# Tables, expert 0 and modulation columns in a two-block transformer kernel: other places in the order of work

### What is the reference?

```python
def first_block(...):                       # DEPTH = 2 layers
    cos, sin = rope_tables(positions)
    for l in range(DEPTH):
        h = layer_norm(ALPHA * h + 0.5 * swiglu(h, ffn1...), ln1...)
        mix = hybrid_mixer(h, cos, sin, w_in[l], ...)   # proj = h @ w_in; delta rule, conv, latent attention
        h = layer_norm(ALPHA * h + mix, ln2...)
        h = layer_norm(ALPHA * h + 0.5 * swiglu(h, ffn2...), ln3...)

def ada_params(c, w, b):                    # the modulation of the second block, four of them
    mod = silu(c) @ w + b                   # 1024 x 3072
    shift, scale, gate = split(mod, 3)

def second_block(x, c, ...):                # layer 0: short conv, swiglu; layer 1: dilated attention, experts
    for i in range(2):
        x = x + gate * mixer(rms_norm_2(x, g) * (1 + scale) + shift)
        x = x + gate * channel(rms_norm_2(x, g) * (1 + scale) + shift)

def moe_swiglu(h, ...):                     # 8 experts, the 2 largest of each token
    top_val, top_idx = top_k(h @ w_router, 2)
    gates = sum(one_hot(top_idx, 8) * softmax(top_val)[..., None])
    out = sum(gates[..., e:e+1] * swiglu_2(h, w_gate[e], w_up[e], w_down[e]) for e in range(8))
```

### What does the change do?

- SyncE fetches the first two weight tiles of expert 0 after the last panel's use and ahead of the plan; the plan's first item is made expert 0 by counting at least one item for it. ScalarE splits these tiles before it waits for the plan, VectorE one of them behind the router's exponential and the other behind the first pick.
- GpSimd makes `ident` first and signals it; TensorE waits for the other constants only ahead of the mixer. The angle tables are computed in each layer's mixer, the band masks in the second block, and GpSimd's work for the mixers stands ahead of its part of the masks.
- At the head of the mixer, TensorE transposes token tile 0, makes 8 of the 24 modulation columns, transposes the parameters, and projects the first panel one token tile at a time; the filler products (`spin`) of this place are gone. The other 16 modulation columns are made behind the lora products.

```diff
@@ -534,6 +534,12 @@
                     ffn_loads(by_k(a["ffn_w_gate_2"][0]), by_k(a["ffn_w_up_2"][0]), by_k(a["ffn_w_down_2"][0]), DEPTH * FFN_LAYER)
+            first = [a[name][0, 0:1].rearrange("o (k p) n -> p (o k) n", p=P) for name in ("moe_w_gate_2", "moe_w_up_2")]
+            c = slice(E_START[0], E_START[0] + E_WIDTH)
+            sp.wait_ge(panel_used, 2 + DEPTH * MIX_USES + len(SECOND_PANELS))
+            sp.dma_start(expert_tile("g0"), first[0][:, :, c]).then_inc(expert_in[E_SLOT["g0"]], 16)
+            sp.wait_ge(grow_done, 4)
+            sp.dma_start(expert_tile("u0"), first[1][:, :, c]).then_inc(expert_in[E_SLOT["u0"]], 16)
             sp.wait_ge(plan_ready, 1)
@@ -552,9 +558,6 @@
-            first = expert(0)
-            sp.dma_start(expert_tile("g0"), first[0][:, :, E_START[0]:E_START[0] + E_WIDTH]).then_inc(expert_in[E_SLOT["g0"]], 16)
-            sp.dma_start(expert_tile("u0"), first[1][:, :, E_START[0]:E_START[0] + E_WIDTH]).then_inc(expert_in[E_SLOT["u0"]], 16)
             with sp.Fori(0, last_item) as i:
@@ -581,14 +584,14 @@
-            for tile, value in ((ident, 0.0), (ones, 1.0), (causal, 0.0), (prefix, 1.0), (strict, 1.0), (same, 1.0),
-                                (in_chunk, 0.0), (level, 1.0)):
+            nc.gpsimd.memset(ident[:], 0.0)
+            keep(ident[:], ALU.not_equal, [[-1, P]], 0, 1, 1.0)
+            pool.drain().then_inc(const_ready, 1)
+            for tile, value in ((ones, 1.0), (causal, 0.0), (prefix, 1.0), (strict, 1.0), (same, 1.0), (in_chunk, 0.0), (level, 1.0)):
                 nc.gpsimd.memset(tile[:], value)
                 nc.gpsimd.memset(small[:, 160 + j:161 + j], float(np.float32(10000.0) ** np.float32(-j / HALF)))
-            keep(ident[:], ALU.not_equal, [[-1, P]], 0, 1, 1.0)
-            pool.drain().then_inc(const_ready, 1)
             keep(causal[:], ALU.is_ge, [[-1, P]], 0, 1, MASKED)
@@ -615,6 +618,20 @@
+            with pool.Fori(0, DEPTH) as l:
...
@@ -622,20 +639,6 @@
             pool.drain().then_inc(setup_done, 1)
-            with pool.Fori(0, DEPTH) as l:
...
@@ -801,20 +804,17 @@
-        def mod_pe(pe, m):
+        def mod_pe(pe, m, columns, blocks=range(24)):
             pe.wait_ge(mod_summed, m + 1)
-            for b in range(24):
-                last = mm(banks[:, 0, b:b + 1], mod_sum[:, b * P:(b + 1) * P], ones[:, 0:1], start=True, stop=True)
-            last.then_inc(mod_col_done, 1)
-        def turn_h(pe, done, mod=None, fill=0):
-            for t in range(TT):
-                if t == 1 and mod is not None:
-                    spin(5, 1)
-                    mod_pe(pe, mod)
-                elif t == 1 and fill:
+            for i, b in enumerate(blocks):
+                last = mm(columns[:, i:i + 1], mod_sum[:, b * P:(b + 1) * P], ones[:, 0:1], start=True, stop=True)
+            return last
+        def turn_h(pe, done, fill=0):
+            for t in range(TT):
+                if t == 1 and fill:
                     spin(5, fill)
@@ -933,21 +933,20 @@
-        def mod_act(act, m):
+        def mod_act(act, m, columns):
             act.wait_ge(mod_col_done, m + 1)
-            act_fn(mod_col[:, bass.ds(m * 24, 24)], banks[:, 0, 0:24], ACT.Copy)
-        def std_act(act, m, eps):
-            for t in range(TT):
+            act_fn(mod_col[:, bass.ds(m * 24, columns.shape[1])], columns, ACT.Copy)
+        def std_act(act, m, eps, tiles=range(TT)):
+            for t in tiles:
                 act.wait_ge(var_ready, m * TT - TT + t + 1)
-        def ht_act(act, before):
-            for i in range(4):
-                t, half = i // 2, i % 2
-                act.wait_ge(turned, before + i + 1)
+        def ht_act(act, before, t):
+            for half in range(2):
+                act.wait_ge(turned, before + 2 * t + half + 1)
                 act_fn(HT[:, 4 * half:4 * half + 4, t * P:(t + 1) * P],
-                       banks[:, (6, 4)[t] + half, :].rearrange("p (b c) -> p b c", b=4), ACT.Copy).then_inc(ht_ready, 1)
+                       banks[:, (6, 0)[t] + half, :].rearrange("p (b c) -> p b c", b=4), ACT.Copy).then_inc(ht_ready, 1)
@@ -1120,14 +1119,39 @@
+            def turn_tile(t, bank):
+                pe.wait_ge(norm_done, l * 6 + 2 + t + 1)
+                for half in range(2):
+                    for j in range(4):
+                        b = 4 * half + j
+                        last = turn(banks[:, bank + half, j * P:(j + 1) * P], H[:, t, b * P:(b + 1) * P])
+                    last.then_inc(turned, 1)
+            def project_tile(tile, j, t):
+                for half in range(2):
+                    c = (2 * j + half) * P
+                    for k in range(KD):
+                        last = mm(banks[:, 4 + j, half * SEQ + t * P:half * SEQ + (t + 1) * P], tile[:, k, c:c + P],
+                                  HT[:, k, t * P:(t + 1) * P], start=k == 0, stop=k == KD - 1)
+                return last
+            turn_tile(0, 6)
+            mod_pe(pe, l * 2, banks[:, 5, 256:264], range(16, 24))
             pe.wait_ge(param_in, l * 208 + 208)
+            turn(banks[:, 5, 0:ROWS], rows[0:ROWS, 0, :])
+            turn(banks[:, 5, P:P + TAPS * CB], rows[0:TAPS * CB, 1, :]).then_inc(param_turned, 1)
+            first_panel = v3(panel_ready(0), 0, KD, PANEL)
+            pe.wait_ge(ht_ready, l * 4 + 2)
+            project_tile(first_panel, 0, 0)
+            turn_tile(1, 0)
+            pe.wait_ge(param_ready, l + 1)
+            project_tile(first_panel, 1, 0)
             pe.wait_ge(ht_ready, l * 4 + 4)
-            turn(banks[:, 7, 0:ROWS], rows[0:ROWS, 0, :])
-            turn(banks[:, 7, P:P + TAPS * CB], rows[0:TAPS * CB, 1, :]).then_inc(param_turned, 1)
-            for use in range(3):
+            project_tile(first_panel, 0, 1).then_inc(pair_done, 1)
+            project_tile(first_panel, 1, 1).then_inc(pair_done, 1)
+            pe.drain().then_inc(panel_used, 1)
+            for use in range(1, 3):
                 projection(use, 2 * use)
-                if use == 0:
-                    pe.wait_ge(param_ready, l + 1)
             for use in range(2):
@@ -1155,6 +1179,8 @@
             pe.drain().then_inc(panel_used, 1)
+            pe.wait_ge(pair_taken, l * 23 + 10)
+            mod_pe(pe, l * 2, banks[:, 5, 0:16], range(16)).then_inc(mod_col_done, 1)
@@ -1399,6 +1425,12 @@
+        def param_act(act, l):
+            act.wait_ge(param_turned, l + 1)
+            act_fn(pcol[:, 0:ROWS], banks[:, 5, 0:ROWS], ACT.Copy)
+            act_fn(mod_col[:, bass.ds(l * 48 + 16, 8)], banks[:, 5, 256:264], ACT.Copy)
+            act_fn(dwcol[:, 0:TAPS * CB], banks[:, 5, P:P + TAPS * CB], ACT.Copy).then_inc(param_ready, 1)
         def mixer_act(act, l):
@@ -1414,9 +1446,9 @@
-            act.wait_ge(param_turned, l + 1)
-            copy(pcol[:, 0:ROWS], banks[:, 7, 0:ROWS])
-            copy(dwcol[:, 0:TAPS * CB], banks[:, 7, P:P + TAPS * CB]).then_inc(param_ready, 1)
+            act.wait_ge(rope_ready, 2 * l + 1)
+            act_fn(sine.rearrange("p s t c -> p (s t c)"), arena[:, 0:P], ACT.Sin)
+            act_fn(cosine.rearrange("p s t c -> p (s t c)"), arena[:, P:2 * P], ACT.Sin)
             for i in range(6):
@@ -1443,6 +1475,7 @@
             last.then_inc(lora_taken, 1)
+            mod_act(act, l * 2, banks[:, 5, 0:16])
@@ -1566,6 +1599,28 @@
+            dve.wait_ge(const_ready, 2)
+            angle, other, turns = arena[:, 0:P], arena[:, P:2 * P], arena[:, 2 * P:3 * P]
+            for i in range(2 * TT):
+                ts(angle[:, i * HALF:(i + 1) * HALF], inv_freq, small[:, 320 + i:321 + i], None, ALU.mult)
+            dve.drain()
+            ts(turns, angle, float(1 / TWO_PI), None, ALU.mult)
+            dve.drain()
+            ts(turns, turns, ROUND, None, ALU.add)
+            dve.drain()
+            ts(turns, turns, ROUND, None, ALU.subtract)
+            for part_ in (PI_A, PI_B, PI_C):
+                dve.drain()
+                stt(angle, turns, -part_, angle, ALU.mult, ALU.add)
+            dve.drain()
+            ts(other, angle, float(np.pi / 2), None, ALU.add)
+            dve.drain()
+            ts(turns, other, float(np.pi), -TWO_PI, ALU.is_gt, ALU.mult)
+            dve.drain()
+            tt(other, other, turns, ALU.add)
+            dve.drain()
+            ts(arena[:, 0:2 * P], arena[:, 0:2 * P], PI_SAFE, -PI_SAFE, ALU.min, ALU.max)
+            dve.drain().then_inc(rope_ready, 2)
             nc.vector.memset(raw[:, :, 0:4], 0.0)
@@ -1820,23 +1875,20 @@
             pe.wait_ge(pos_ready, 1)
-            turn(banks[:, 0, 0:P], rows[:, 0, :])
-            turn(banks[:, 0, P:P + 32], rows[0:32, 1, :])
-            turn(banks[:, 0, 160:164], small[0:2 * TT, 192:192 + P]).then_inc(setup_turned, 1)
-            pe.wait_ge(col_ready, 1)
-            pe.wait_ge(const_ready, 2)
+            turn(banks[:, 3, 0:P], rows[:, 0, :])
+            turn(banks[:, 3, P:P + 32], rows[0:32, 1, :])
```

(56 more changed lines are left out.)

### Where does the old version spend its time?

How to read it: one execution, slowest core, us unless ns; L and a number is a source line. 1 busy time by engine, 2 the same in 40 slices (tenths; PEclk the granted TensorE clock), 3 DMA queues, 4 the chain that set the end, 5 groups by cost and what they waited for, 6 DMA issues and landing times.

```text
span 3185.7 us, 41716 instructions
## 1 busy us (share of the span) xinstructions
PE 3006.7 (94%) x15954; PEld 2473.2 (78%) x15954; DVE 1887.4 (59%) x2376; ACT 1358.8 (43%) x1556; POOL 47.6 (1%) x93
## 2 busy tenths in 40 slices
PE   6999998999999999899999999987999999999998
PEld 6987786589899868766997599454877877787776
DVE  6663733277676364325770354154877788778877
ACT  4431311144444122213441254133666766676665
POOL 2000010000000000000000000000000000000000
PEclk9999999999999999989999999998999999999999
DMA  7754321377577232117763365323988998899886
GB/s 253 244 180 146 118 105 55 106 264 240 200 261 243 105 139 106 55 53 238 238 210 106 125 199 171 117 75 107 373 308 304 346 335 311 314 344 343 308 317 224
DMA packets 373337, 659.67 MB, mean 207 GB/s; under 512 B 9034, under 2 KB 195256, under 8 KB 373240
## 3 DMA queue, kind: packets, MB, share of 16 engines
q1 hardware_dynamic: 373240, 658.31, 59.0%
HBM read 657.23 MB, written 1.05 MB: 207 GB/s over the span
## 4 chain that ended last, share of the span: by engine, by line
PE 78%; DVE 7%; issue 5%; ACT 3%; DVEq 2%; DMA 2%; PEld 2%; PEldq 1%; ACTq 0%; SPq 0%
PE banks L649 16%; PE banks L650 16%; PE banks L651 16%; PE banks L1109 10%; PE banks L1874 3%; PE banks L1906 3%; PE banks L1266 2%; PE banks L645 2%; DVE ffn_arena L974 1%; DVE mod_sum L967 1%; PE banks L722 1%; PE banks L1149 1%; PE banks L794 1%; DVE expert_rest L1035 1%; PE banks L808 1%
## 5 line engine op out<-in xcount | busy, mean ns | idle before, releaser
L649 PE MATMUL banks<-ffn_arena 128*128 128x256 f32 (+1 forms) x3460 | 1168.4, 338 | 65.6 <-DVE expert_rest L1035 33.0
L651 PE MATMUL banks<-ffn_arena 128*128 128x256 f32 (+1 forms) x3460 | 1151.0, 333 | 0.0
L649 PEld LDWEIGHTS banks<-ffn_arena 128*128 128x128 f32 x3460 | 662.6, 191 | 141.1 <-issue 42.0
L1035 DVE TENSOR_TENSOR expert_rest<-expert_raw,ffn_arena 128x2048 fp32r<-128x2048 f32 (+1 forms) x306 | 648.1, 2163 | 117.2 <-ACT ffn_arena L896 112.7
L651 PEld LDWEIGHTS banks<-ffn_arena 128*128 128x128 f32 x3460 | 662.3, 191 | 69.2
L650 PE MATMUL banks<-ffn_arena 128*128 128x256 f32 (+1 forms) x2200 | 673.5, 306 | 0.0
L896 ACT ACTIVATE ffn_arena<-expert_raw 128x2048 fp32r<-128x2048 f32 (+1 forms) x306 | 538.4, 1810 | 259.9 <-PE banks L651 111.6
L650 PE MATMUL banks<-expert_rest,ffn_arena 128*128 128x512 f32 (+1 forms) x1224 | 467.1, 382 | 0.0
L650 PEld LDWEIGHTS banks<-ffn_arena 128*128 128x128 f32 x2200 | 424.3, 193 | 17.4 <-issue 0.5
L1109 PE MATMUL banks<-HT,panel 128*128 128x256 f32 x1408 | 311.9, 383 | 2.7 <-issue 2.7
L1109 PEld LDWEIGHTS banks<-HT,panel 128*128 128x128 f32 x1408 | 268.4, 192 | 42.1 <-issue 5.9
(11 more groups left out here) (396 smaller groups left out, 2726.6 us busy)
## 6 DMA issues: line engine op xcount, KB each, us to landing
expert_raw<-in_moe_w_gate_dram SPq DMA_DIRECT2D x45, 2048.0 KB, 7.9
expert_raw<-in_moe_w_up_dram SPq DMA_DIRECT2D x45, 2048.0 KB, 7.9
expert_raw<-in_moe_w_down_dram SPq DMA_DIRECT2D x45, 2048.0 KB, 7.8
gate_w<-in_ffn_w_gate_dram SPq DMA_DIRECT2D x55, 1024.0 KB, 5.4
up_w<-in_ffn_w_up_dram SPq DMA_DIRECT2D x55, 1024.0 KB, 5.4
down_w<-in_ffn_w_down_dram SPq DMA_DIRECT2D x55, 1024.0 KB, 5.4
mod_unit<-in_mod_w_dram SPq DMA_DIRECT2D x48, 1024.0 KB, 5.2
panel<-in_w_in_dram SPq DMA_DIRECT2D x24, 2048.0 KB, 7.9
```

What stands on the lines that cost most here:

```text
L649: mm(out, w[0], x[0], start=start, stop=False)
L651: return mm(out, w[1], x[0], start=False, stop=stop)
L1035: last = tt(rest[:, half, :], tile[:, half, :], high[:, half, :].bitcast(F32), ALU.subtract)
```

### How long did it take before?

| | |
|---|---|
| time, median of 3 | 3188.7 us (3179.16 to 3189.58) |
| the profiled execution: its time, its span | 3187.59 us, 3185.7 us |
| busy share: PE, PEld, DVE, ACT, POOL | 94%, 78%, 59%, 43%, 1% |
| mean granted TensorE clock | 0.977 |
| chain that ended last: PE, DVE, ACT | 78%, 7%, 3% |
| mean weight load of the projections (PEld L1109) | 192 ns |
| DMA rate over the span | 207 GB/s |

### Did it help?

Change in run time: -0.48%.

| | before | after |
|---|---|---|
| time, median of 10 each | 3182.28 us (3178.24 to 3189.58) | 3170.79 us (3158.80 to 3175.27) |
| ratio after to before | | 0.9952, 95% interval 0.9938 to 0.9966 |
| the profiled execution: time, span | 3187.59, 3185.7 us | 3173.36, 3171.5 us |
| mean granted TensorE clock in it | 0.977 | 0.974 |

By the recorded ratio the change makes the kernel 0.48% faster, which is 15.3 us of 3182 (10.8 to 19.7 by the interval). The ratio is not the quotient of the two medians, which lie 11.5 us apart. The profiled pair differs by 14.2 us. The forecast was 3170 us, a gain of 18 us counted from the 3188.7 us of the first three executions of before.

A forecast was written before the change was run, and what follows sets the result against it. TensorE, busy 94% of the span, was taken as the bound, so only its idle places pay: -10.5 (start) - 4.4 (mixers, 2.2 per layer) - 3.3 (router) = -18 us, or 3170 us, range 3160 to 3181.

The forecast's parts named there:

- Start: Ahead of the first gate split: angle tables move into the mixer, split begins at 10.5 us instead of 21.12, saving 10.5 us.
- Mixer heads: Head of each layer's mixer, tile-0 transposes through first panel: shrinks from 27.6 to about 22 us.
- the strongest rival: First panel: half-width matmuls bound by weight loads at 0.19 us cost 8 us more per layer; slower overall had chance 0.03.
- 0.119 for going by columns: First panel in the mixer head: us per half-width matmul if columns set its cost; 0.137 if like the transposes, 0.128 taken.
- Behind the lora products: Each mixer, after lora: 32 modulation matmuls (4.9 us) come back, 1.5 us of idle time takes some, +3.4 us.
- Router: Router to first expert matmul: early fetch of expert 0 nets -1.3 us, perhaps 2 more; 3.3 us in the sum.
- the delay: Routing arithmetic: one expert-0 split, two halves or 4.5 us, stands inside it, so routing ends some 4 us later.
- the 2 us more from later splits: Experts after the router: splits of the next units no longer queue, perhaps 2 us saved.

The follow-up runs named there:

- run 48: Not a run label: in "the six kernels run 48 of them", run is a verb and 48 counts one-column matmuls; no time or ratio belongs to it.

### Why was the prediction right in its total, and which steps missed?

By the recorded ratio the change is 0.48% faster (0.34 to 0.62), and the main cause is the start: with only the start of the change made, the kernel took 0.9969 of the time before (9.9 us), and the first feed-forward matmul moved from 27.2 to 18.0 us. The rest is mostly the head of the two mixers. The stretches add up so: start 9.1, mixers 6.4 (2.4 and 4.0), router 1.0, together 16.5 us, where the ratio gives 15.3 (10.8 to 19.7).

- **Start: forecast 10.5 us from the move of the angle tables, got 9.1.** The tables had kept ScalarE from the weights' first split, which began at 21.12 us and now begins at 11.94. Nothing took their place later: with only the start changed, the head of the mixer took 28.0 us as before, and the whole mixer of layer 1 387.8 us for 387.7 at the same granted clock, though VectorE and ScalarE compute the tables in it. But the forecast named one of two causes. In the kernel before, TensorE's first 16 transposes also waited for GpSimd's constants until 19.41 us and ended at 23.02; now they begin at 8.62. With the tables moved and that wait kept, the split of the second token tile could not begin before 23.02, and with 1.0 us of ScalarE, 1.2 of VectorE and 0.2 up to the matmul, as in the kernel before, the first matmul would stand near 25.4 us: an estimate by which the tables alone give 2 us of the 9. By it both waits had to go; no run takes away only one of them. The size was 1.4 us off, and 1.28 of that is a ScalarE table load between the setup and the first split, which stands in both kernels (at 19.82 and at 10.64 us) and which the forecast left out. The Trainium skill (ScalarE: Activation LUTs, What ACT_TABLE_LOAD costs) puts a load at about 1283 ns, and the trace agrees with 1.28 us; it adds a drain of about 1380 ns to each switch, and of that this place shows nothing, as the load began where the ACTIVATE before it ended (10.45 and 0.18) and the next ACTIVATE began 1.30 us after the load (10.64 to 11.94).

- **Mixer heads: forecast a saving of 5.6 us each, got 7.9 and 9.5.** Products of half the width go by their columns: they cost 0.112 us each at full clock (96 in 10.72 us), half of the 0.220 of full-width ones (64 in 14.07), and far from the 0.19 of their weight loads, which was the strongest rival. The forecast took 0.128; its 0.119 for going by columns came from a panel that ran partly at the lower clock. The 16 one-column matmuls left in the head cost 1.68 us where it took 2.4. Above all it had no term for the clock. The kernel before ran at half clock for 10.2 us in each head, from within its 48 one-column matmuls on; the kernel after for 3.4 us in layer 0 and not at all in layer 1, which is also why the two savings differ. As half clock for 10.2 us costs 5.1, some 5 of the 9.5 us in layer 1 are clock, by this estimate, and the new order itself gives 4.4.

- **Behind the lora products: forecast 3.4 us lost in each layer, got 5.5.** The forecast took 4.9 us for the 32 one-column matmuls less 1.5 us of idle time filled. In layer 0 they cost 5.2 us, and the 16 transposes behind them 3.52 us for 1.94, because TensorE's clock fell during the run of one-column matmuls and stayed down for 6.8 us; in layer 1 the loss of 5.5 us includes 1.1 in the panel behind. So part of the low clock that left the heads comes back here. The two misses of the mixer nearly cancel in layer 0 and less so in layer 1: -2.2 us a layer was forecast, -2.4 and -4.0 came.

- **Router: the step that missed most. Forecast 1.3 us and perhaps 2 more, all 3.3 in the sum; got 1.0.** The forecast had the delay right: the split of expert 0's first weight tile inside the routing arithmetic holds the plan up by 4.4 us (4 forecast), as ScalarE starts its half only behind the exponential and VectorE then works 4.5 us on it; between gather and first expert matmul 5.6 us are won back. The 1.0 us is against two kernels with the old router part whose gather fell into the low clock too (39.6 us from router to experts for 38.6); against the profile of the kernel before, whose gather ran at full clock, the way is 0.6 us longer. Of the 2 us more from later splits the profiled pair shows 0.3 (14.0 us apart at the first expert matmul, 14.3 at the last instruction). The kernel after ran 23 us at half clock behind that matmul and the kernel before 20, which is worth some 1.6 us by the same estimate, so the 2 us are neither shown nor excluded. With the early fetch, the ScalarE split and everything else kept, and only VectorE's split of that tile moved behind the first pick, the way from router to experts fell from 38.6 to 34.2 us, and the time by 5.3 us at one clock (ratio to before 0.9942). The fetch ahead of need was worth 5.4 us, and its place in VectorE's order gave 4.4 of them back.

The forecast time of 3170 us was met to 1 us partly by luck. It was counted from a median of three executions, 3188.7 us, and ten of the same kernel gave 3182.3. As a gain, 18 us were forecast and 15.3 measured, and there the misses cancel in part: 1.4 us too much for the start, 2.0 too little for the mixers, 2.3 too much for the router.

What is not settled: by time alone the parts are hardly told apart. The recorded ratios of the start alone, of start and mixers and of the whole change (0.9969, 0.9959, 0.9952) have intervals of 0.0014 to 0.0016 to either side. At one clock the start gives 10.3 us, the mixers 5.4 more and the router part no difference (3169.5 and 3170.1 us). The 1.0 us of the router rests on the stretch in two traces with its change (38.6 and 38.7 us) and two without (39.6 each), and the sizes of the mixers' parts on one trace of each kernel.

### What carries over to other kernels?

Work that nobody needs yet, in front of the first useful instruction of the slowest chain, costs up to its full length, once every other wait that ends as late is gone too; anywhere a busy engine hides it, it costs nothing, even done twice. Work made early for one engine has to be fitted where the other engines idle: put the split behind the last instruction that somebody waits for, not behind the first at which its data are there. And when a part of some microseconds is judged in a kernel of three milliseconds whose clock wanders, compare stretches of the traces between two landmarks, not the ends, and read the granted clock of each stretch beside its length.

### What did the runs show of the hardware?

TensorE's clock fell while it was busy without a gap, in runs of one-column matmuls. The kernel before in windows around its 48 such matmuls (221.3 to 228.6 us), columns: window, length, PE busy (count), PEld, DVE, ACT, POOL, granted clock, DMA share, GB/s:

```profile
223.00:226.00 3.00, 3.00 (x22) 3.00 (x21) 1.92 (x4) 0.34 (x1) 0.00 (x0) 0.70 0.00 0
226.00:229.00 3.00, 3.00 (x16) 3.00 (x16) 0.00 (x0) 0.00 (x0) 0.00 (x0) 0.50 0.00 0
229.00:232.00 3.00, 2.31 (x11) 1.82 (x10) 0.00 (x0) 1.48 (x5) 0.00 (x0) 0.50 0.01 3
232.00:235.00 3.00, 3.00 (x10) 2.45 (x9) 0.00 (x0) 0.23 (x2) 0.00 (x0) 0.59 0.03 5
235.00:238.00 3.00, 3.00 (x16) 2.64 (x15) 0.00 (x0) 0.00 (x0) 0.00 (x0) 1.00 0.00 0
```

and the kernel after around its 32 (326.9 to 332.1 us):

```profile
328.00:331.00 3.00, 3.00 (x20) 3.00 (x19) 0.57 (x4) 0.08 (x1) 0.00 (x0) 0.63 1.00 343
331.00:334.00 3.00, 3.00 (x16) 3.00 (x16) 0.00 (x0) 0.18 (x1) 0.00 (x0) 0.50 0.92 344
334.00:337.00 3.00, 3.00 (x15) 2.84 (x14) 0.00 (x0) 1.33 (x3) 0.00 (x0) 0.73 0.03 13
```

A granted clock of 0.50 is the level of 1.2 GHz, 1.00 that of 2.4. In the kernel before the low stretch that began within the 48 one-column matmuls lasted 10.2 us (224.2 to 234.5) and reached into the first panel. Over all traces the 48 at a head were followed by 10.2 us five times and by 6.8 once, the 16 at a head by 3.4 us twice and by none four times. The 32 behind the lora products had 6.8 us in all six places, from 1.9 to 3.0 us after their start, and the three kernels without them had no low clock there. In the twelve places outside the heads where the six kernels run 48 of them, the clock fell within the run every time. What else around a head may lower the clock no run separates. The work behind such a run pays: eight transposes took 1.82 us for 1.10. That the clock has these two levels is also what the Trainium skill says (TensorE: Matmul & The Clock Gate, Part 1), and the rows agree.

The same gather of 32 matmuls took 3.84 us at a granted clock of 1.00 in one profile and 5.46 to 5.54 at 0.67 to 0.69 in five others, with much the same wait ahead of it (2.2 to 2.4 us) in three of those. Between executions of one kernel the mean granted clock went from 0.973 to 0.981, and the time of the kernel before with it, from 3193 to 3172 us: more than the whole change is worth.
